# Router scores from raw rows, the choice built pair by pair, and three more rooms for expert weights

## The edit

Router: the router matrix is multiplied with the gain once, and the products of its shift are summed once. Half tiles of raw `x` are turned, kept with plain copies and scored. The root and the shift sum are applied to the scores in `experts`; the last tile is scaled there, and the exponential's table is loaded earlier.

Choice: the counts come from four products with wider operands. `choice` holds one pair (128 x 4 x 128), and the next pair's is written while the present pair's gate products run. `chosen_turned`, `choice_weighted`, `choice_turned` and `expert_out` have one buffer each in place of two, the first in a row that is no longer used. The turning of the weighted choice stands behind the gate and up products. In the space so freed lie four late rooms in place of one.

Cut to its core:

```diff
+LATE_ROOMS = 4
...
 
-            def turn_tile(t):
-                pe.wait_ge(scaled.sem, scaled(t + 1))
-                if t == 0:
+            def turn_part(j):
+                h, t = j // TX, j % TX
+                flow.wait_taken(pe, last + j + 1)
+                if j < 2:
                     wait_kept(pe, JOBS - 1)
                 else:
-                    for side in range(2):
-                        pe.wait_ge(kept[side].sem, kept[side]((KD, JOBS - KD)[side] + t))
-                for h in range(2):
-                    for q in range(4):
-                        ins = nc.tensor.transpose(kit.ps[:, 6 + h, q * P:(q + 1) * P], normed[:, t, (4 * h + q) * P:(4 * h + q + 1) * P], kit.ident)
-                    ins.then_inc(turned.sem, 1)
-
-            def score(t):
-                for side in range(2):
-                    pe.wait_ge(kept[side].sem, kept[side]((KD, JOBS - KD)[side] + t + 1))
-                for k in range(KD):
-                    ins = nc.tensor.matmul(kit.ps[:, 4, t * E:(t + 1) * E], hT[:, k, t * P:(t + 1) * P], router[:, k, :], start=(k == 0), stop=(k == KD - 1))
+                    pe.wait_ge(kept[1 - j % 2].sem, kept[1 - j % 2]((JOBS - KD, KD)[j % 2] + j // 2))
+                for q in range(4):
+                    at = (4 * h + q) // 2 * 2 * P + q % 2
+                    ins = nc.tensor.transpose(kit.ps[:, 6 + j % 2, q * P:(q + 1) * P], x[:, t, at:at + 2 * P - q % 2:2], kit.ident)
+                ins.then_inc(turned.sem, 1)
+
+            def score(t, h):
+                j = h * TX + t
+                pe.wait_ge(kept[1 - j % 2].sem, kept[1 - j % 2]((JOBS - KD, KD)[j % 2] + j // 2 + 1))
+                for k in range(4 * h, 4 * h + 4):
+                    ins = nc.tensor.matmul(kit.ps[:, 4 + t % 2, t // 2 * E:t // 2 * E + E], hT[:, k, t * P:(t + 1) * P], router[:, k, :], start=(k == 0), stop=(k == KD - 1))
                 return ins
+
+            def score_shift():
+                pe.wait_ge(router_ready.sem, router_ready(1))
+                nc.tensor.matmul(kit.ps[:, 5, 2 * E:3 * E], kit.part("ones"), shift_sums[:, :], start=True, stop=True)
 
             for j in range(KD):
                 turn(j)
@@ -3355,15 +3363,17 @@
             behind = {n: lambda n=n: turn_delta(KD + n) for n in range(KD)}
             for n in range(2):
                 behind[from_delta + TX + 1 + n] = lambda n=n: (turn_sum(2 * KD + 2 * n), turn_sum(2 * KD + 2 * n + 1))
-            behind[last + TX + 1] = lambda: turn_tile(0)
-            behind[last + TX + 2] = lambda: (turn_tile(1), flow.wait_taken(pe, last + TX), pe.wait_ge(loaded.sem, loaded(32)), score(0))
-            behind[last + TX + 3] = lambda: (turn_tile(2), score(1))
+            behind[last + TX] = lambda: (turn_part(0), turn_part(1))
+            behind[last + TX + 1] = lambda: (turn_part(2), turn_part(3), turn_part(4))
+            behind[last + TX + 2] = lambda: (turn_part(5), score_shift(), score(0, 0), score(0, 1), score(1, 0))
+            behind[last + TX + 3] = lambda: (turn_part(6), score(1, 1), score(2, 0))
             halves = {last + 1: lambda: turn_sum(2 * KD + 4), last + 2: lambda: (turn_sum(2 * KD + 5), turn_sum(2 * KD + 6)),
                       last + 3: lambda: (turn_sum(2 * KD + 7), wait_kept(pe, JOBS - 1))}
             flow.tensor(pe, {from_delta: lambda pe: wait_kept(pe, 2 * KD - 1), last: lambda pe: wait_kept(pe, 2 * KD + 3)}, halves, behind)
-            turn_tile(TX - 1)
-            score(TX - 2)
-            score(TX - 1).then_inc(scored.sem, 1)
+            score(3, 0)
+            turn_part(7)
+            score(2, 1)
+            score(3, 1).then_inc(scored.sem, 1)
 
         def keep(eng, side, j):
...
-        def keep_tile(eng, side, t):
-            eng.wait_ge(turned.sem, turned(JOBS + 2 * t + side + 1))
-            for q in range(4):
-                k = 4 * side + q
-                dst, src = hT[:, k, t * P:(t + 1) * P], kit.ps[:, 6 + side, q * P:(q + 1) * P]
-                if side:
-                    ins = nc.scalar.activation(dst, src, ACT.Identity, scale=g2[:, k:k + 1], bias=shift2[:, k:k + 1])
-                else:
-                    ins = nc.vector.tensor_scalar(dst, src, g2[:, k:k + 1], shift2[:, k:k + 1], ALU.mult, ALU.add)
-            ins.then_inc(kept[side].sem, 1)
+        def keep_part(j):
+            h, t = j // TX, j % TX
+            dst = hT[:, 4 * h:4 * h + 4, t * P:(t + 1) * P]
+            src = kit.ps[:, 6 + j % 2, :].rearrange("p (k n) -> p k n", k=4)
+            if j % 2:
+                nc.vector.tensor_copy(dst, src).then_inc(kept[0].sem, 1)
+            else:
+                nc.scalar.activation(dst, src, ACT.Copy).then_inc(kept[1].sem, 1)
+
+        def take_part(eng, j):
+            eng.wait_ge(turned.sem, turned(JOBS + j + 1))
+            keep_part(j)
 
         def scalar(act):
...
-            act.wait_ge(gains_ready.sem, gains_ready(1))
+            take_part(act, 0)
+            take_part(act, 2)
             for t in range(TX):
+                if t == 1:
+                    take_part(act, 4)
+                if t == 3:
+                    take_part(act, 6)
                 flow.wait_taken(act, last + TX + t + 1)
                 if t:
                     act.wait_ge(rooted.sem, rooted(t))
                 nc.scalar.activation(sq, x[:, t, :], ACT.Square, scale=D ** -0.5, accum_out=ss[:, t:t + 1]).then_inc(summed.sem, 1)
                 act.wait_ge(summed.sem, summed(t + 1))
                 root(kit, ss[:, t:t + 1]).then_inc(rooted.sem, 1)
-                if t:
-                    keep_tile(act, 1, t - 1)
-            keep_tile(act, 1, TX - 1)
+            nc.scalar.activation(sq[:, 0:1], kit.eps, ACT.Exp)
 
         def vector(dve):
             nc.vector.scalar_tensor_tensor(g2[:, :], cols[:, 32:40, 0], 1.0, g2[:, :], ALU.add, ALU.mult).then_inc(gains_ready.sem, 1)
@@ -3420,19 +3435,27 @@
                     flow.wait_taken(dve, u0 + n + 1)
                     nc.vector.tensor_tensor(gate[:, t, at], gate[:, t, at], gate[:, t, D + 512 * c:D + 512 * c + 512], ALU.add).then_inc(mixed.sem, 1)
             dve.wait_ge(loaded.sem, loaded(32))
+            step(dve, nc.vector.tensor_tensor(shifted_router[:, :, :], router[:, :, :], shift2.unsqueeze(2).broadcast_to([P, KD, E]), ALU.mult))
+            nc.vector.tensor_reduce(shift_sums[:, :], shifted_router[:, :, :].rearrange("p k e -> p e k"), AX_X, ALU.add)
+            step(dve, nc.vector.tensor_tensor(router[:, :, :], router[:, :, :], g2[:, :].unsqueeze(2).broadcast_to([P, KD, E]), ALU.mult))
+            dve.sem_inc(router_ready.sem, 1)
             dve.wait_ge(x_landed.sem, x_landed(16))
             for n in range(TX):
                 flow.vector(dve, last + n)
             for t in range(TX):
                 flow.vector(dve, last + TX + t)
+                take_part(dve, 2 * t + 1)
                 dve.wait_ge(rooted.sem, rooted(t + 1))
                 step(dve, nc.vector.reciprocal(ss[:, t:t + 1], ss[:, t:t + 1]))
-                nc.vector.tensor_scalar(normed[:, t, :].rearrange("p (i j q) -> p i q j", j=2, q=P), x[:, t, :].rearrange("p (i q j) -> p i q j", j=2, q=P),
-                                        ss[:, t:t + 1], None, ALU.mult).then_inc(scaled.sem, 1)
-                if t:
-                    keep_tile(dve, 0, t - 1)
-            keep_tile(dve, 0, TX - 1)
+                if t < TX - 1:
+                    scale_tile(kit, normed, x, ss, t)
         elementwise(kit, vector=vector, scalar=scalar, tensor=tensor, sync=sync)
+
+
+def scale_tile(kit, normed, x, roots, t):
+
+    return kit.nc.vector.tensor_scalar(normed[:, t, :].rearrange("p (i j q) -> p i q j", j=2, q=P), x[:, t, :].rearrange("p (i q j) -> p i q j", j=2, q=P),
+                                       roots[:, t:t + 1], None, ALU.mult)
 
 
 def rope_axes(kit, dve, tmp, v, cos, sin):
...
 
     nc = kit.nc
     step = kit.dve_step
     E = N_EXPERTS
-    SLOTS_ALL = E * CAP
     with ExitStack() as st:
         sb = lambda name, shape: kit.sb(st, name, shape)
-        choice = sb("choice", [P, TX, SLOTS_ALL])
+        choice = sb("choice", [P, TX, P])
         aff = sb("affinity", [P, TX, E])
-        xe = sb("chosen_turned", [P, 2, KD, P])
-        weighted = sb("choice_weighted", [P, 2, TX, P])
-        back = sb("choice_turned", [P, 2, SEQ])
-        weights.add_room(sb("expert_weights_late", [P, ExpertStream.ROOM]))
+        slot = sb("slot", [P, TX, E])
+        xe = rows[:, 0, :].rearrange("p (k n) -> p k n", k=KD)
+        weighted = sb("choice_weighted", [P, TX, P])
+        back = sb("choice_turned", [P, SEQ])
+        late = sb("expert_weights_late", [P, LATE_ROOMS, ExpertStream.ROOM])
+        for i in range(LATE_ROOMS):
+            weights.add_room(late[:, i, :])
+
+        def choose(p):
+            of_pair = lambda v: v.unsqueeze(3).broadcast_to([P, TX, 2, CAP])
```

(98 more changed lines are left out.)

## The program it belongs to

```python
SEQ, D, N_EXPERTS, EXPERT_FF = 512, 1024, 16, 1408      # cap = 2 * 512 // 16 = 64

def modulate(x, g, shift, scale):
    return rms_norm_2(x, g) * (1.0 + scale) + shift

def expert_choice_moe(h, router_w, w_gate, w_up, w_down):
    affinity = jax.nn.softmax((h @ router_w).astype(F32), axis=-1)
    gate, idx = lax.top_k(jnp.swapaxes(affinity, 1, 2), cap)
    xe = jax.vmap(lambda hb, ib: hb[ib])(h, idx)
    hid = jax.nn.silu(jnp.einsum('becd,edf->becf', xe, w_gate)) * jnp.einsum('becd,edf->becf', xe, w_up)
    ye = jnp.einsum('becf,efd->becd', hid, w_down) * gate[..., None].astype(h.dtype)
    return jax.vmap(lambda ib, yb: jnp.zeros((n_tok, d), yb.dtype).at[ib.reshape(-1)].add(yb.reshape(-1, d)))(idx, ye)

h2 = modulate(x_mid, norm2_g, mod_x[3], mod_x[4])
x = x_mid + mod_x[5] * expert_choice_moe(h2, router_w, w_gate, w_up, w_down)
```

## The kernel as it stood

| what | value |
|---|---|
| median of 3 runs | 3101.15 us (3101.02 to 3102.97) |
| profiled execution | 3098.93 us |
| its span in the trace | 3097.1 us |
| PE (TensorE matmul) busy | 2831.2 us, 91% |
| DVE (VectorE) busy | 1151.6 us, 37% |
| mean granted TensorE clock | 0.956 |
| first pick product / first gate product begins | 2443.12 / 2454.24 us |

### One profiled run, no edit

The page is one execution under the profiler, slowest core; times in us unless marked ns, Lnnn a source line. Parts: engine busy times, 40 slices in busy tenths (PEclk is TensorE's granted clock), DMA queues, the critical chain, the costliest instruction groups (busy, mean ns, idle before and its releaser), DMA issues. The chain is left out here.

```text
span 3097.1 us, 42572 instructions
## 1 busy us (share of the span) xinstructions
PE 2831.2 (91%) x18111; PEld 1639.0 (53%) x18111; DVE 1151.6 (37%) x2249; ACT 663.6 (21%) x1524; POOL 295.3 (10%) x383
## 2 busy tenths in 40 slices
PE   5899999899898989998999898999999699999988
PEld 3344574446577445567888743664444444444443
DVE  1033362178244268725666566440012311111111
ACT  2011241101243155314333215331001100000000
POOL 0000020000001000004656401100000000000000
PEclk9999999898897989999999999999999799999999
DMA  8341003333000331101110133004220499999998
GB/s 274 144 149 60 1 1 122 75 82 83 0 1 1 122 135 55 35 5 40 38 36 30 65 110 136 1 1 198 82 81 1 187 427 426 427 426 427 427 427 359
DMA packets 137871, 441.23 MB, mean 142 GB/s; under 512 B 29666, under 2 KB 42918, under 8 KB 110157
## 3 DMA queue, kind: packets, MB, share of 16 engines
q1 hardware_dynamic: 137682, 438.50, 36.8%
HBM read 428.21 MB, written 10.26 MB: 142 GB/s over the span
## 5 line engine op out<-in xcount | busy, mean ns | idle before, releaser
L340 PE MATMUL banks<-weight_ring,rows_turned 128*128 128x512 f32 (+1 forms) x1576 | 679.1, 592 | 38.0 <-DMA weight_ring<-in_l_w_in 18.5
L340 PEld LDWEIGHTS banks<-weight_ring,rows_turned 128*128 128x128 f32 x1576 | 299.7, 195 | 407.5 <-issue 380.0
L2438 PE MATMUL banks<-rows_turned,weight_ring 128*128 128x512 f32 (+1 forms) x640 | 225.7, 512 | 1.5 <-PEq L1367 1.5
L3974 PE MATMUL banks<-weight_ring,chosen_turned 128*64 128x512 f32 (+1 forms) x696 | 174.5, 558 | 10.3 <-DMA weight_ring<-in_w_up 6.5
L3974 PE MATMUL banks<-expert_weights_early,chosen_turned 128*64 128x512 f32 (+1 forms) x672 | 169.3, 558 | 11.5 <-DMA expert_weights_early<-in_w_up 8.0
L2438 PEld LDWEIGHTS banks<-rows_turned,weight_ring 128*128 128x128 f32 x640 | 122.5, 192 | 96.2 <-issue 87.0
L1435 PE MATMUL banks<-weight_ring,mix_turned 128*128 128x512 f32 x320 | 138.3, 593 | 3.3 <-DMA weight_ring<-in_l_w_out 1.9
L4076 DVE TENSOR_TENSOR hidden<-hidden,banks 128x512 f32<-128x512 f32 (+1 forms) x24 | 14.0, 638 | 325.5 <-PE banks L3974 325.5
L3974 PEld LDWEIGHTS banks<-weight_ring,chosen_turned 128*64 128x64 f32 x696 | 62.4, 137 | 97.7 <-issue 94.0
L340 PE MATMUL banks<-weight_ring,branch_turned 128*128 128x512 f32 x256 | 112.3, 593 | 0.8 <-ACT branch_turned L3371 0.8
L3974 PEld LDWEIGHTS banks<-expert_weights_early,chosen_turned 128*64 128x64 f32 x672 | 60.8, 137 | 95.1 <-issue 91.7
(11 more groups left out here) (541 smaller groups left out, 4436.2 us busy)
## 6 DMA issues: line engine op xcount, KB each, us to landing
weight_ring<-in_w_gate SPq DMA_DIRECT2D x29, 1408.0 KB, 17.1
weight_ring<-in_w_up SPq DMA_DIRECT2D x29, 1408.0 KB, 15.2
expert_weights_early<-in_w_gate SPq DMA_DIRECT2D x28, 1408.0 KB, 18.9
expert_weights_early<-in_w_up SPq DMA_DIRECT2D x28, 1408.0 KB, 16.3
expert_weights_early<-in_w_down SPq DMA_DIRECT2D x36, 1024.0 KB, 17.0
weight_ring<-in_w_down SPq DMA_DIRECT2D x35, 1024.0 KB, 17.6
weight_ring<-in_l_w_in SPq DMA_DIRECT2D x15, 2048.0 KB, 8.2
weight_ring<-in_ada_w SPq DMA_DIRECT2D x12, 2048.0 KB, 13.9
```

What stands on the lines that cost most here:

```text
L340: ins = kit.nc.tensor.matmul(self.bank(u), lhsT, rhs, start=(k == 0), stop=(k == nk - 1))
L2438: ins = nc.tensor.matmul(kit.ps[:, bank(u), 0:n], w[:, k, f * P:(f + 1) * P], hT[:, k, h0:h0 + n], start=(k == 0), stop=(k == KD - 1))
L3974: ins = nc.tensor.matmul(kit.ps[64 * s:64 * s + 64, 3 * mat + i, 0:nn], xe[:, p % 2, k0 + j, s * CAP:(s + 1) * CAP], w[s][:, j, n0:n0 + nn ...
```

## Expected

Weight transfers at 427 GB/s were taken to bound the expert stage, after a serial router chain. 3101 less 15.5 us before the first product, less 10 us for three rooms, is 3075.5 us; predicted 3075, range 3068 to 3084 us.

## Timing with the edit

The edit hardly moved the run time (-0.42%).

The kernel after the change takes 3088.94 us (median of 5 runs, 3086.81 to 3091.3), beside 3102.97 us for the kernel before on the same chip. The ratio is 0.9958, with a 95% interval of 0.9947 to 0.997: about 13 us faster, where 26 us were forecast. (One of the five runs of the kernel before took 7336.06 us; the ratio leaves it out.) The profiled executions differ by less (3098.93 and 3091.3 us), because the one after lost 6.2 us ahead of the change, in code that the change does not touch; they are the first row of the table, and the other rows leave them out. The forecast's unsplit 1 us for small terms is shared between the two rows before the gate product.

What follows compares the result with a forecast made beforehand.

Steps and rivals of the forecast that it cites:

- unsplit 1 us for small terms: Before the gate product: earlier table load, dropped copy and moved turning bring about 1 us net of two added small operations.
- The size of the gain: Whole kernel: 15.5 us before the first product and 10 us from three rooms, 3101 to 3075.5 us; chance of faster 0.95.
- The stream keeps 427 GB/s: Expert stage: bytes not yet on the chip arrive at 427 GB/s, 259.5 MB in 608 us with twelve rooms.
- a fall: Stream into twelve rooms falls from 427 to 404 GB/s: 642 us, kernel about 3110 us; chance of slower 0.02.
- Three rooms are worth 10 us: Expert stage: twelve rooms leave 608 us of stream, nine leave 618 us, if all are full before the products start.
- The weights set the end: Expert stage: the weights' transfers at 427 GB/s set its end; work added inside the pairs fits in the wait.
- In each pair TensorE waits some 18 us for an up matrix: Expert pairs: TensorE waits some 18 us for an up matrix, and added compare, turning and single buffers fit in it.
- The output product's stage grows by 1.5 us: Before the last output product: about 1.5 us of transposes move ahead of it.
- The chain from the last product's scaling to the first gate product: Router chain before the experts: shorter way to the scores, counts 2.5 us less, compare 4 us less, small terms 1 us.
- The turning moved behind the gate products: Before the first gate product: part of the small terms' net 1 us, forecast in the table as 0.5 us saved.

## Afterwards

### Why the prediction was half right

- **The size of the gain (26 us forecast, about 13 us measured).** The main cause of the gap is the weight stream's rate. The change put a tile of 16 bytes ahead of the weight rooms, so that they no longer begin at a multiple of 256 bytes, and the stream fell from 427 to 422 GB/s, which costs 8.0 us of the expert stage (629.7 us, and 621.7 us with the rooms put back on such a multiple and all else kept). The gain itself has two causes: a shorter router chain, and three more rooms filled before the experts start.
- **"The stream keeps 427 GB/s" failed.** This is the step that failed: the forecast took the rate from the trace before (427 GB/s), and it was 422 GB/s after. It named a fall only as what could make the change slower, for a stream into twelve rooms. Not the number of rooms did it: with nine rooms in the new place the stream also ran at 422 GB/s, and the old kernel with an unused tile of 32 bytes ahead of its rooms fell to 422 GB/s and took 3111.03 us instead of 3105.68.
- **"Three rooms are worth 10 us" held.** With early and late rooms at a multiple of 64 bytes in both, nine rooms took 3100.27 us and twelve 3089.4 us. In the change as made the gain was nearly cancelled: the expert stage shortened by 2.9 us only.
- **"The weights set the end" held.** In the kernel after the stream runs at 422 GB/s without a pause through the pairs, and the added work inside them stayed hidden: the expert stage with the rooms at multiples of 256 is 10.9 us shorter than before, which leaves nothing for it.
- **"In each pair TensorE waits some 18 us for an up matrix" was a misreading.** The row of 18.55 us is a transfer from issue to landing, during which TensorE works on earlier chunks. From 2690 to 2770, about one pair, TensorE is idle 7.7 us in the kernel before and 8.6 us in the kernel after. So the room for added work was less than half of what the forecast counted on; it sufficed.
- **"The output product's stage grows by 1.5 us" was a term set too small; it grew by 4.4 us.** The forecast counted transposes alone. But five more of the router's products stand among the last four output products as well (13 in place of 8, their rows 3.40 us in place of 1.86), beside eight more transposes (24 in place of 16). In the three traces of the new router order without a change of the clock in that stretch it grows by 2.7 us (33.7 against 31.0 us). In the three others, this one among them, the granted clock also fell to 0.50, the 1.2 GHz level, for some 3 us just after the router's products of 16 columns, and the stage took 35.4 us. Windows of the kernel after:

```profile
2398.00:2400.00 2.00, 2.00 (x14) 1.48 (x12) 1.72 (x3) 0.22 (x1) 0.00 (x0) 1.00 0.00 0
2400.00:2402.00 2.00, 2.00 (x19) 2.00 (x20) 1.58 (x3) 0.95 (x1) 0.00 (x0) 0.98 0.00 0
2402.00:2404.00 2.00, 2.00 (x6) 1.28 (x6) 1.32 (x2) 0.49 (x3) 0.00 (x0) 0.50 0.00 0
```

- **The chain from the last product's scaling to the first gate product lost 15.4 us, where 17 were forecast.** Up to the softmax 8.1 us went instead of 9.5. The last transposes start 1.4 us after the last sum has ended, behind products of earlier half tiles, and the last eight products took 2.70 us, where they took 2.01 us in the three traces without the clock's fall. From the softmax to the first pick product 7.1 us went, as forecast (counts 4.45 to 1.9 us, compare 4.63 to 0.69 us). The turning moved behind the gate products gave 0.2 us instead of 0.5: the first pick products ran 9.45 us in place of 8.92, and 8.73 to 8.81 us in the traces without the fall. In those three traces this whole chain is 16.7 to 16.8 us shorter than before, close to the forecast.
- **What the clock's fall took.** With the output product's stage counted in, the way to the first gate product got 11 us shorter instead of 15.5. The three traces with the fall are 3.1 us longer there than the three without (1.7 in the output product's stage, 1.4 behind it), a cost that the forecast did not have.
- **What stays open.** The ring, 224 bytes past a multiple of 256, costs 0.7 us for four of twelve rooms, while moving the other eight by 32 or 64 bytes costs 7 to 8 us. The records of single packets (a packet is one partition's 11264 bytes) show the same: in every kernel with the early and late rooms off a multiple of 256, those into the ring take 426 ns in the experts' stage too, in place of 422 ns, while the first ring rooms, filled after a pause shortly before the experts, take 422 ns in all eight kernels. The loss is thus not one price per room, and no run tells which offsets are dear. A multiple of 128 bytes was not tried.

The Trainium skill, page "DMA: Bandwidth & Descriptors", section "How a descriptor splits into AXI transactions", says that transfers are cut at addresses that are multiples of 256 bytes, and that a piece which starts off one needs an extra transaction for its beginning. By that account 11264 bytes make 44 transactions when they start on a multiple and 45 when not, an estimate of 2% from the page. The page states the rule for reads; here the moved side is the one written. The runs agree that a multiple of 256 bytes suffices and one of 64 does not (427 or 428 against 422 or 423 GB/s), and that the loss does not grow in proportion to the size of a partition's piece (2 to 4 ns for 4096, 8192 and 11264 bytes). But 4 ns of 422 is 1%, the stream's loss is 1.2%, and the ring's small price does not fit one extra transaction per piece; there the measurement decides.

### What to carry to other kernels

When a kernel is bound by its loads, the place of the buffers is part of the change: compare each streamed buffer's start address before and after, and keep it at a multiple of 256 bytes. Here a 16-byte tile ahead of them cost 8 us, beside some 13 us that the change gained in all. More buffers help a stream that never pauses by about what they hold at its start (three rooms, 4.3 MB, 10 to 11 us), and only once. To judge such parts by a trace, measure the stage between two fixed instructions and not the whole span, which moved by 6 us ahead of the change. And read a transfer's row in the chain as its time from issue to landing: how long an engine waits stands in that engine's own rows.

### What was not expected of the hardware

- The rate of loads into SBUF depended on the start address modulo 256: 427 to 428 GB/s at a multiple, 422 to 423 GB/s at 32 or 64 bytes past one, with 2 to 4 ns more for a packet, the part of a transfer that one partition gets (426 in place of 422 ns for 11264 bytes). Within each execution it held from 2530 to 3000 us to 1 or 2 GB/s.
- The granted clock fell to 0.50 while TensorE was busy all the time (2.00 of 2.00 us in each window above), right after small products of 16 columns, and not in every execution (three of six). It fell in unchanged code of the second layer too, there during products of 64 to 256 columns, and moved the rest of that execution by 4.8 us.
